# Order of the three product kinds within a weight unit of the input projection, in a hybrid decoder step on one core

**Profiler page.** The page is one execution under the profiler, slowest core; times in us unless marked ns, Lnnn a source line. Parts: engine busy times, 40 slices in busy tenths (PEclk is TensorE's granted clock), DMA queues, the critical chain, the costliest instruction groups (busy, mean ns, idle before and its releaser), DMA issues.

```text
span 1327.6 us, 24803 instructions
## 1 busy us (share of the span) xinstructions
PE 1265.3 (95%) x10323; PEld 1208.3 (91%) x10323; DVE 687.5 (52%) x992; ACT 575.4 (43%) x1094; POOL 436.5 (33%) x408
## 2 busy tenths in 40 slices
PE   7999999999999999999999999999999979999993
PEld 6999999889999999999999989988889979999992
DVE  7764443775346474746555563785533362322334
ACT  6663335554355546464545544332233522322231
POOL 3130003545535252535544364824201150100013
PEclk9999999999999999999999999999999999999997
DMA  7224354232221221212121222567663323333313
GB/s 305 94 78 131 125 158 148 80 107 77 88 80 58 65 66 59 80 46 86 58 80 59 80 81 66 206 191 246 233 200 117 95 92 127 103 112 112 111 50 128
DMA packets 44719, 148.65 MB, mean 112 GB/s; under 512 B 5104, under 2 KB 6640, under 8 KB 44352
## 3 DMA queue, kind: packets, MB, share of 16 engines
q1 hardware_dynamic: 36144, 120.29, 28.3%
q10 hardware_dynamic: 8352, 26.28, 5.9%
q0 software_dynamic: 112, 0.50, 0.1%
HBM read 131.74 MB, written 15.31 MB: 111 GB/s over the span
## 4 chain that ended last, share of the span: by engine, by line
PE 77%; DVE 10%; ACT 5%; issue 4%; DMA 2%; POOL 2%; DVEq 0%; ACTq 0%; SPq 0%; POOLq 0%
PE ps L827 40%; PE ps L1141 17%; PE ps L736 11%; PE ps L771 2%; PE ps L775 2%; DMA out_s_ssd<-d_st 2%; DVE conv_a L1716 1%; ACT L1168 1%; DVE h_lo L1589 1%; DVE fin L2060 1%; ACT s_l L1168 1%; DVE w_lo L1574 1%; ACT w_hi L1168 1%; ACT L1164 1%; POOL w_lo L2072 1%
## 5 line engine op out<-in xcount | busy, mean ns | idle before, releaser
L827 PE MATMUL ps<-h_hi,w_hi 128*128 128x260 f32 x1920 | 418.4, 299 | 17.0 <-DVE w_lo L1574 12.6
L1168 ACT ACTIVATE w_hi<-w_raw 128x512 fp32r<-128x512 f32 x352 | 212.3, 623 | 414.4 <-PE ps L827 209.8
L827 PE MATMUL ps<-h_lo,w_hi 128*128 128x260 f32 x1920 | 387.4, 283 | 0.0
L827 PE MATMUL ps<-h_hi,w_lo 128*128 128x260 f32 x1920 | 387.3, 283 | 0.0
L827 PEld LDWEIGHTS ps<-h_hi,w_hi 128*128 128x128 f32 x1920 | 298.4, 190 | 39.0 <-issue 32.0
L827 PEld LDWEIGHTS ps<-h_hi,w_lo 128*128 128x128 f32 x1920 | 297.5, 189 | 0.0
L827 PEld LDWEIGHTS ps<-h_lo,w_hi 128*128 128x128 f32 x1920 | 297.2, 189 | 0.0
L1574 DVE TENSOR_TENSOR w_lo<-w_raw,w_hi 128x512 fp32r<-128x512 f32 x216 | 158.0, 753 | 255.7 <-ACT w_hi L1168 255.3
L2072 POOL TENSOR_TENSOR w_lo<-w_raw,w_hi 128x512 fp32r<-128x512 f32 x136 | 184.8, 1360 | 271.3 <-ACT w_hi L1168 271.1
L1141 PE MATMUL ps<-y_hi,w_hi 128*128 128x260 f32 x640 | 129.7, 284 | 8.2 <-DVE y_lo L2044 5.6
L1141 PE MATMUL ps<-y_lo,w_hi 128*128 128x260 f32 x640 | 129.8, 284 | 0.0
(11 more groups left out here) (368 smaller groups left out, 1703.6 us busy)
## 6 DMA issues: line engine op xcount, KB each, us to landing
w_raw<-in_w_in SPq DMA_DIRECT2D x120, 512.0 KB, 3.7
w_raw<-in_w_out SPq DMA_DIRECT2D x40, 512.0 KB, 3.6
w_raw<-in_w_mem SPq DMA_DIRECT2D x16, 512.0 KB, 3.6
x_t<-in_x_t SPq DMA_DIRECT2D x8, 520.0 KB, 7.6
fin<-in_x_t SPq DMA_DIRECT2D x8, 520.0 KB, 4.5
out_y_t<-fin SPq DMA_DIRECT2D x8, 520.0 KB, 2.7
s_l<-rows_d SPq DMA_DIRECT2D x16, 256.0 KB, 3.6
g_e<-rows_d SPq DMA_DIRECT2D x16, 256.0 KB, 3.6
```

Of the source, the lines that this page charges most:

```text
L827: last = mm(out[:, hf, :], w[:, g % 2, P * (at_k % 8):P * (at_k % 8) + P], a[:, at_k, HALF * hf:HALF * hf + HALF], start=(at_k == 0 and j ...
L1168: return nc.scalar.activation(out, in_, func, **more)
```

**Starting point.**

- median of 3 runs: 1330.07 us (1328.76 to 1330.49)
- profiled execution, its own time: 1329.47 us
- span of its profile: 1327.6 us
- granted TensorE clock, mean: 0.989 of full
- TensorE products busy: 1265.3 us, 95%
- TensorE weight loads busy: 1208.3 us, 91%
- VectorE busy: 687.5 us, 52%
- ScalarE busy: 575.4 us, 43%
- GpSimd busy: 436.5 us, 33%

**Task.**

```python
h = rmsnorm(x, norm_w)
proj = jnp.einsum('bld,de->ble', h, w_in)          # D_MODEL = 2048 rows; 60 tiles of 128 columns in the kernel
xbc_in, dt_raw, qkv_in, b_raw, a_raw, q_mem, z = jnp.split(proj, splits, axis=-1)
...                                                # conv, SSD, gated DeltaNet, attention, head norms
y = y * mix_norm_w.astype(f32) * jax.nn.silu(z.astype(f32))
out = jnp.einsum('ble,ed->bld', y.astype(x.dtype), w_out)
return (x + out).astype(x.dtype), ...
```

**Modification.** In all tiles but tile 0 and the shared ones, a unit's 48 products are put in another order: first the 32 that use high weights (block by block: high and low activations, both halves), then the 16 that use low weights. The steps stay, with six products each: a unit's first six products are cut from the new list for its first step, the next six for the second, and so on. At the unit's start TensorE waits for the high part alone; the wait for the low part stands before the first product with low weights, the 33rd.

```diff
                 g, b = unit_of(it)
-                if b == 0:
+                if b == 0 and (n == 0 or shared(n)):
                     unit_ready(g)
+                elif b == 0:
+                    pe.wait_ge(*upto("w_hi_done", 2 * (g + 1)))
                 steps = [(kk, 0), (kk, 1)]
...
                 out = proj_ps(n)
-                for j in range(3):
-                    for at_k, hf in steps:
-                        w, a = ((w_hi, h_hi), (w_hi, h_lo), (w_lo, h_hi))[j]
-                        last = mm(out[:, hf, :], w[:, g % 2, P * (at_k % 8):P * (at_k % 8) + P], a[:, at_k, HALF * hf:HALF * hf + HALF],
-                                  start=(at_k == 0 and j == 0), stop=(at_k == KT - 1 and j == 2))
+                products = [(j, at_k, hf) for j in range(3) for at_k, hf in steps]
+                if n > 0 and not shared(n):
+                    first_k = kk - b
+                    products = [(j, first_k + x, hf) for x in range(8) for j in range(2) for hf in range(2)] + [(2, first_k + x, hf) for x in range(8) for hf in range(2)]
+                    products = products[6 * b:6 * b + 6]
+                for j, at_k, hf in products:
+                    if n > 0 and not shared(n) and (j, at_k % 8, hf) == (2, 0, 0):
+                        pe.wait_ge(*low_part(g, 2))
+                    w, a = ((w_hi, h_hi), (w_hi, h_lo), (w_lo, h_hi))[j]
+                    last = mm(out[:, hf, :], w[:, g % 2, P * (at_k % 8):P * (at_k % 8) + P], a[:, at_k, HALF * hf:HALF * hf + HALF],
+                              start=(at_k == 0 and j == 0), stop=(at_k == KT - 1 and j == 2))
                 if b == 7:
                     last.then_inc(sem("unit_used"), 1)
```

**After the run.** About level: a run takes 0.48% less time than it did.

| | before | after |
|---|---|---|
| median | 1330.07 us (1328.76 to 1331.85, 5 runs) | 1323.97 us (1321.49 to 1326.28, 5 runs) |
| profiled execution, its own time | 1329.47 us | 1322.12 us |
| its span | 1327.6 us | 1320.3 us |

The ratio is 0.9952, 95% interval 0.9934 to 0.9969: the kernel became faster by 6.4 us (4.1 to 8.8), by the medians 6.1 us.

The account below looks back on a forecast made before the run. TensorE, busy 95% of the span, was taken to bound the kernel. Gaps worth at most 4.1 us, less about 1 us given back, left 3.1 us: 1330.07 - 3.1 = 1327.0 us, range 1325.2 to 1330.4.

Parts of the forecast that it names:

- TensorE bounds the kernel and no busy time goes: Where the change acts, TensorE is busy 1265.3 us of 1327.6 us, 95%; only idle time at unit starts can go.
- a wait in the middle of a row of products: Slower case, chance 0.06: broken overlap of weight load and product costs 0.06 us in each of 90 units, 5.4 us.
- the gap at 36.58 us: TensorE's 1.36 us wait for VectorE's low part, placed in tile 0, which the change leaves alone; no gain counted.
- The sum: Idle time at unit starts in tiles 1 to 18 and 33 to 59: at most 4.1 us goes, 3.1 us kept.
- some of the gain comes back: About 1 us given back, with TensorE's 1.02 us wait for the state at 864.47 paced by VectorE and GpSimd.
- the five gaps that the sum counted: Gaps at starts of touched units: 0.63, 1.56, 0.28, 0.76 and 1.47 us; all can go, but only 0.87 of the last.

**Why the prediction was wrong: the direction held, the size was half.**

The main cause of the gain, 6.1 us by the medians, is the wait for the low weights at the start of a unit. With the wait left in its old place and only the order changed, the kernel took 1329.82 us against 1329.88 us, ratio 1.0002 (0.9991 to 1.0013): within 1.5 us the order of the products is worth nothing by itself, it only makes the moved wait possible. The largest single part found is tile 1, with a gap before its first unit: with the change in tile 1 alone the kernel took 1327.35 us, 2.8 us (1.1 to 4.5) faster than before. The prediction had put this unit's gap outside the change.

Eight kernels were traced, one execution each: the kernel before, the changed one, the new order with the wait in its old place, the change in tiles 1 to 18 alone, in tiles 33 to 59 alone, in tile 1 alone and everywhere but in tile 1, and the changed kernel with the old wait put back in three units (the second of tile 40, both of tile 48).

**Held in part: TensorE bounds the kernel and no busy time goes.** The 10323 products are the same and TensorE stayed 95% busy, and most units had no gap and gained nothing. But of the 7.3 us between the two spans only 2.6 us were idle time; 4.7 us were busy time (1265.3 us before, 1260.6 us after), in part because a product counts as busy for longer at half clock (a pair 0.64 us, for 0.40 us at full clock).

**Held: no price for a wait in the middle of a row of products.** The prediction named 0.06 us in each of 90 units, 5.4 us, as the way to a slower kernel. After the change no product with low weights had a gap before it.

**Failed: the gap at 36.58 us was put to tile 0.** By the measured times this was the step that cost most. The projection's waits for VectorE's low part were 12.6 us in three; the prediction called 11.2 us of them tile 0's, which the change leaves alone. But tile 0 ends at 34.8 us; the last product before the gap is the one that goes with its last block, and the product behind the gap is the first of tile 1. Two lines of the trace before show it, and two more show what VectorE did: sums of squares for the input's norm, and only then the low part:

```profile
34.81 0.40 PE L785 MATMUL ps<-h_hi,wsm_lo 128*32 128x260 f32 x2
36.58 0.47 PE L827 MATMUL ps<-h_hi,w_hi 128*128 128x260 f32 x2 [1.36 <-DVE w_lo L1574]
...
33.80 1.42 DVE L1595 TENSOR_TENSOR x_sq<-x_sq,conv_a 128x1040 f32<-128x1040 f32 x1
35.15 1.88 DVE L1574 TENSOR_TENSOR w_lo<-w_raw,w_hi 128x512 fp32r<-128x512 f32 x3
```

The sum had 0.63 us for all of tiles 1 to 18, the gap of tile 12; with the change in these tiles alone the kernel became 4.3 us (2.7 to 5.9) faster. For tiles 33 to 59 it had 3.5 us less about 1 us given back; there 1.7 us (0.3 to 3.1) were measured.

The gap is also worth more than its 1.36 us in that trace. In the four traces with the wait at the unit's start, tile 1 began at 36.54 to 36.81 us, however early TensorE had finished tile 0: VectorE's low part sets that time. In the four with the moved wait it began 0.23 or 0.24 us after the start of tile 0's last pair of products, at 34.41 to 35.89 us. The gap was 1.36, 1.45, 2.22 and 2.28 us, and behind the two longer ones TensorE ran 3.41 us at half clock. The mean gap, (1.36 + 1.45 + 2.22 + 2.28)/4 = 1.8 us, and a loss of about 1.5 us (as measured at tile 48 below) in two of four, 0.75 us, make 2.6 us as an estimate. Against it stands that two of the four traces with the moved wait had a stretch at half clock at 90 to 91 us instead, which cost 1.5 us each, and none of the other four had one there; with that the estimate is 1.8 us. The measured 2.8 us (1.1 to 4.5) holds both.

**Failed: the clock was left out of the sum.** The prediction counted idle time only. In the trace before, the gap of 1.56 us at tile 40 and that of 1.47 us at tile 48 each had a stretch of 3.41 us at a granted clock of 0.50 close behind, 1.2 GHz of 2.4; there products follow each other at 0.22 instead of 0.12 us. At tile 48 the gap itself shrank by only 0.47 us, while TensorE's lead grew by 1.98 us: 1.5 us came from the clock. Across the eight traces the link is closer for tile 48 than for tile 40. At tile 48's second unit half clock stood in four of five traces with the old wait, and in none of the three with the moved one; in the fifth, with the change in tiles 1 to 18 alone, tile 48 had no gap, and half clock stood behind a gap of 1.27 us at tile 47's second unit. At tile 40 it stood in three of five with the old wait, and in one of three with the moved one, there behind the wait that took the gap's place. The page "TensorE: Matmul & The Clock Gate" of the Trainium skill, in its section "HAM oscillation — how this bites in real kernels", tells of waits of 3 to 5 us between bursts of products that let the clock fall, and counts half of the time at the lower clock as lost. The gaps here were shorter, 1.47 and 1.56 us, and the clock fell all the same. By the page's half, 3.41 us cost 1.7 us, an estimate; the 1.5 us at tile 48 agree roughly.

In this pair of traces the clock gave 1.5 us at tile 48 and 1.1 us at tile 40, where 0.4 us of it was lost again at the next wait. The measured times do not show such a gain: with the change in tiles 33 to 59 alone the kernel became 1.7 us (0.3 to 3.1) faster, about what the gaps' idle time gives by itself (1.5 us in the pair), and less than the 4 us that the gaps and both stretches would make.

**Half right: some of the gain comes back.** The prediction gave back 1 us, at TensorE's wait for the decode state (`d_st`). That wait grew from 1.02 to 1.35 us only. The larger return was at tile 40, at a wait that it didn't name: the gap of 1.56 us vanished, and the DeltaNet product that reads `g_natm`, soon behind the gap, waited 2.42 us for VectorE instead of 0.63 us. VectorE's work for it had moved with the rest by 3.24 us, no more (its `g_natm` started at 769.00 us before and 765.76 us after), so closing this gap gave next to nothing. Other gaps gave more than their idle time: 0.63 us became 0.84 us at tile 12, and 0.19 us became 0.42 us at tile 4. The idle time is counted from the recorded end of a product, and in a dense row the next one starts about 0.16 us before that end (34.18 + 0.40 us, next start 34.41 us, with the change in tile 1 alone); so closing a gap gives back that much more. In the pair of traces the five gaps that the sum counted gave about 2.3 us (0.84 us at tile 12, nothing at tile 40, about 0.3 us at tiles 45 and 46 less what the wait for the state took, 0.68 and 0.47 us at tile 48), against 3.1 us predicted. The last of these had been put at 0.87 us. What the sum didn't count was larger: 1.3 us at tile 1, 0.4 us at tile 4, 2.6 us of clock.

**By chance: 0.6 us of the profiled pair.** Of the 7.3 us between the two spans, 0.61 us were there before anything had changed, since the clock rose at 13.64 us in one trace and 15.08 us in the other.

The parts add up within their intervals. The change in tiles 1 to 18 alone gave 4.3 us (2.7 to 5.9) and in tiles 33 to 59 alone 1.7 us (0.3 to 3.1), 6.0 us together; tile 1 alone and everything but tile 1 gave 2.8 and 2.4 us, 5.2 us together. The whole change gave 6.4 us (4.1 to 8.8) by its ratio, so both sums lie within its interval.

What stays open: why the clock falls behind a gap in one execution and not in the next; and how much of the whole gain is clock in an average execution. With the old wait put back in one unit of tile 40 and both of tile 48 the kernel took 1325.71 us, ratio 0.9968 (0.9956 to 0.9980), against 0.9952 (0.9934 to 0.9969) for the whole change; the trace had half clock at tile 48 again, but the times don't part it from chance.

**What to carry to other kernels.**

Before a gap is called out of a change's reach, find the tile and unit on both its sides; a step's number in the program decides, not a guess from the time in the trace. Count for each gap not only its idle time, but what stands behind it: the next wait (a product that waits for an engine with a timetable of its own takes the gain away) and a stretch at half clock (which adds to it). A wait near a kernel's start that another engine ends at a fixed time can be worth more than one trace shows, when the time at which TensorE arrives varies.

**What the runs showed of the hardware.**

At the starts of projection units, gaps of 1.1 to 2.3 us had 3.41 or 6.83 us at half clock (1.2 GHz), beginning in the gap or within 3 us behind it, in some executions and not in others: the same 1.56 us at tile 40 with it in the kernel before, with the new order alone and with the change in tile 1 alone, and without it with the change in tiles 1 to 18 alone and with the three waits put back. Behind this gap stood another of 0.62 or 0.63 us each time. Gaps of 2.41 and 2.42 us before the DeltaNet product that reads `g_natm` went without it in two of three traces, and so did one of 2.24 us at 898.47 us before a decode product, with the change everywhere but in tile 1. The gap at 88 to 92 us in front of the memory's norm, 1.59 us, had it behind it in two of the eight traces (change in tiles 1 to 18 alone, three waits put back). One of 2.13 us ahead of the output projection, at 1058 to 1067 us, had it within 1.3 us in seven traces; in the changed kernel's it came 9 us later, behind a further gap of 2.10 us.

The clock's first rise came between 13.19 and 16.23 us in eight traces, though the program is the same up to there. The same page of the Trainium skill says, in its section "What's actually happening", that the moment of this rise varies from run to run of one kernel, by half a microsecond either way. The traces agree that it varies, but over 3.0 us; counted from TensorE's first product the rise came 2.9 to 5.9 us later. The wait behind tile 0 turned an earlier rise into a longer gap: 2.2 to 2.3 us where the clock rose at 13.2 to 13.4 us, 1.4 to 1.5 us where it rose at 14.5 to 15.1 us.
